# Final layer norm from a provisional mean of six tiles, with squares added on GpSimd

## What was changed

Before the last output tile TensorE sums the first six tiles into `ps[4]`. While the last tile is made, VectorE centres tiles 0 to 6 by that provisional mean, ScalarE squares them into RB, and GpSimd adds the squares of tiles 0 to 6 into `RB[:, 0, :]`. After the last tile it is centred and squared too; TensorE sums tiles 6 and 7 of RC (the first six sum to zero), which gives the shift d between the two means, and sums the squares. The variance is the mean square less d squared. VectorE subtracts d from tiles 0 to 5, GpSimd from tiles 6 and 7, ahead of the scaling. Apart from this, two pairs of semaphores (`wr_in` and `wdt_in`, `dt_full` and `cs_full`) become one each.

```diff
@@ tensor
             for i in range(KT):
                 e = PE_OUT + i
+                if i == KT - 1:
+                    pe.wait_ge(rsum_ok, KT - 3)
+                    mm(ps[4][:, :], ones[:, :], SQ[:, 1, :], start=True, stop=True).then_inc(mu_full, 1)
                 for last in range(2):
...
-            pe.wait_ge(rsum_ok, KT - 2)
-            mm(ps[4][:, :], ones[:, :], SQ[:, 1, :], start=True, stop=False)
-            pe.wait_ge(r_ok, KT)
-            mm(ps[4][:, :], ones[:, :], RA[:, KT - 1, :], start=False, stop=True).then_inc(mu_full, 1)
-            stats(ST_VAR, KT, 5)
+            pe.wait_ge(cen_ok, KT - 1)
+            mm(ps[2][:, :], ones[:, :], RC[:, KT - 2, :], start=True, stop=False)
+            pe.wait_ge(sq_used, ST_VAR + KT - 2)
+            mm(ps[5][:, :], ones[:, :], RB[:, 0, :], start=True, stop=False)
+            pe.wait_ge(cen_ok, KT)
+            mm(ps[2][:, :], ones[:, :], RC[:, KT - 1, :], start=False, stop=True).then_inc(mu_full, 1)
+            pe.wait_ge(sq_ready, ST_VAR + KT)
+            mm(ps[5][:, :], ones[:, :], RB[:, KT - 1, :], start=False, stop=True).then_inc(sq_used, 1)
@@ scalar
-            norm(7, ST_VAR, KT, 5, lambda k: RC[:, k, :], lambda k: act.wait_ge(cen_ok, k + 1), eps2)
+            act.wait_ge(x_lo, 16 + KT)
+            for k in range(KT):
+                act.wait_ge(cen_ok, k + 1)
+                A(RB[:, k, :], RC[:, k, :], ACT.Square).then_inc(sq_ready, 1)
+            act.wait_ge(d_ok, 1)
+            A(SQ[:, 1, :], SQ[:, 0, :], ACT.Square).then_inc(sq_ready, 1)
+            act.wait_ge(sq_used, ST_VAR + KT)
+            act.wait_ge(rinv_used, 7)
+            link(A(RINV[:, :], SQ[:, 1, :], ACT.Ln, bias=eps2))
+            A(RINV[:, :], RINV[:, :], ACT.Exp, scale=-0.5).then_inc(rinv_ok, 1)
@@ vector
+            def centre(k):
+
+                v.scalar_tensor_tensor(RC[:, k, :], ps[4][:, :], -1.0 / (D - 2 * P), RA[:, k, :], ALU.mult,
+                                       ALU.add).then_inc(cen_ok, 1)
...
-                if i >= 2:
+                if 2 <= i < KT - 1:
...
+                if i == KT - 1:
+                    dve.wait_ge(mu_full, 1)
+                    for k in range(KT - 1):
+                        centre(k)
                 state_out(i)
...
-            dve.wait_ge(mu_full, 1)
-            for k in range(KT):
-                v.scalar_tensor_tensor(RC[:, k, :], ps[4][:, :], -1.0 / D, RA[:, k, :], ALU.mult,
-                                       ALU.add).then_inc(cen_ok, 1)
-            dve.wait_ge(cen_ok, KT)
+            centre(KT - 1)
+            dve.wait_ge(mu_full, 2)
+            v.tensor_scalar(SQ[:, 0, :], ps[2][:, :], 1.0 / D, None, ALU.mult).then_inc(d_ok, 1)
+            dve.wait_ge(d_ok, 1)
+
+            def moved(k):
+
+                v.tensor_tensor(RC[:, k, :], RC[:, k, :], SQ[:, 0, :], ALU.subtract).then_inc(d_ok, 1)
+
+            moved(0)
+            dve.wait_ge(sq_ready, ST_VAR + KT + 1)
+            dve.wait_ge(sq_used, ST_VAR + KT - 1)
+            v.scalar_tensor_tensor(SQ[:, 1, :], ps[5][:, :], 1.0 / D, SQ[:, 1, :], ALU.mult,
+                                   ALU.subtract).then_inc(sq_used, 1)
+            for k in range(1, KT - 2):
+                moved(k)
+            dve.wait_ge(d_ok, KT - 1)
             dve.wait_ge(rinv_ok, 8)
             for k in range(KT):
+                if k >= KT - 2:
+                    dve.wait_ge(far_ok, k - KT + 3)
@@ gpsimd
+            for k in range(1, KT - 1):
+                pool.wait_ge(sq_ready, ST_VAR + k + 1)
+                if k > 1:
+                    pool.wait_ge(sq_used, ST_VAR + k - 1)
+                g.tensor_tensor(RB[:, 0, :], RB[:, 0, :], RB[:, k, :], ALU.add).then_inc(sq_used, 1)
+            pool.wait_ge(d_ok, 1)
+            pool.wait_ge(sq_ready, ST_VAR + KT)
+            for k in range(KT - 2, KT):
+                g.tensor_tensor(RC[:, k, :], RC[:, k, :], SQ[:, 0, :], ALU.subtract).then_inc(far_ok, 1)
```

More of the change, by code:

```diff
@@ L236, in build @@
         c_in = sem("c_in")
-        wr_in = sem("wr_in")
-        wdt_in = sem("wdt_in")
+        w_small = sem("w_small")
         rev_in = sem("rev_in")
@@ L283, in build @@
         lnm_ok = sem("lnm_ok")
-        dt_full = sem("dt_full")
+        heads_full = sem("heads_full")
         mod_ok = sem("mod_ok")
@@ L302, in build @@
         xbc_ok = sem("xbc_ok")
-        cs_full = sem("cs_full")
         cs_ok = sem("cs_ok")
@@ L327, in build @@
         mu_full = sem("mu_full")
+        d_ok = sem("d_ok")
+        far_ok = sem("far_ok")
         fin_ok = sem("fin_ok")
@@ L858, in _ @@
             stats_summed(ST_H2, KT, 2)
-            pe.wait_ge(wr_in, 16)
+            pe.wait_ge(w_small, 32)
             for k in range(KT):
@@ L1021, in _ @@
                 last.then_inc(acc, 1)
-            pe.wait_ge(wdt_in, 16)
+            pe.wait_ge(w_small, 32)
             pe.wait_ge(ev[0], PE_XT // 2 + 1)
@@ L1028, in _ @@
                               start=(k == 0), stop=(k == KT - 1))
-            last.then_inc(dt_full, 1)
+            last.then_inc(heads_full, 1)
             pe.wait_ge(xbc_ok, 12)
@@ L1069, in _ @@
                 last = mm(ps[1][:, 64 + c * 16:80 + c * 16], ones[:, :], adt_t[:, c, :], start=True, stop=True)
-            last.then_inc(cs_full, 1)
+            last.then_inc(heads_full, 1)
             c_times_b(0)
@@ L1279, in _ @@
             act.dma_start(ext_row[:, 255:640], rel_d[:, 0:385]).then_inc(rev_in, 16)
-            act.dma_start(w_r[:, :, :], wr_d).then_inc(wr_in, 16)
-            act.dma_start(wdt[:, :, :], wdt_d).then_inc(wdt_in, 16)
+            act.dma_start(w_r[:, :, :], wr_d).then_inc(w_small, 16)
+            act.dma_start(wdt[:, :, :], wdt_d).then_inc(w_small, 16)
             act.wait_ge(c_in, 32)
@@ L2066, in _ @@
                 x_turned(i)
-            dve.wait_ge(dt_full, 1)
+            dve.wait_ge(heads_full, 1)
             link(v.tensor_tensor(dt_t, ps[0][:, 0:64].rearrange("p (t h) -> p t h", t=TT),
@@ L2079, in _ @@
             lo(M_Z + 2)
-            dve.wait_ge(cs_full, 1)
+            dve.wait_ge(heads_full, 2)
             link(v.tensor_copy(cs_t, ps[1][:, 0:64].rearrange("p (t h) -> p t h", t=TT)))
```

## The computation

```python
def layer_norm(u, g, b):
    mu = jnp.mean(uf, axis=-1, keepdims=True)
    var = jnp.mean(jnp.square(uf - mu), axis=-1, keepdims=True)
    out = (uf - mu) * lax.rsqrt(var + NORM_EPS_2) * g + b

def second_block(...):
    ...
    mix = jnp.concatenate([y_att, y_ssm], axis=-1)
    out = jnp.einsum('bse,ed->bsd', mix, w_out[layer])
    x = layer_norm(alpha * x + out, ln_g[layer], ln_b[layer])
    return x
```

## Where the time went without the edit

| what | value |
|---|---|
| median of 3 runs | 1360.57 us (1356.29 to 1363.35) |
| time of the profiled execution | 1356.34 us |
| its span | 1354.6 us |
| TensorE busy | 1252.3 us (92%) |
| VectorE / ScalarE / GpSimd busy | 614.1 / 463.5 / 161.9 us |
| window 1320.90 to 1331.80, the last output tile | PE 10.90, DVE 2.77, ACT 0.00, POOL 0.00 us busy |
| window 1333.80 to 1341.80, centring, squares, sums | PE 6.57, DVE 4.87, ACT 5.03, POOL 0.00 us busy |
| window 1341.80 to 1345.80, the root | PE 1.14, DVE 0.00, ACT 3.86, POOL 0.00 us busy |

### Its profile

One profiled execution on the slowest core, in us unless ns is written; L12 is line 12 of the kernel. 1 busy time (PEld: TensorE's weight loads), 2 busy tenths in 40 slices (PEclk: granted clock), 3 DMA queues, 4 the chain that ended last, 5 costly groups with the idle time before them and its releaser, 6 DMA issues.

```text
span 1354.6 us, 17658 instructions
## 1 busy us (share of the span) xinstructions
PE 1252.3 (92%) x6932; PEld 887.1 (65%) x6932; DVE 614.1 (45%) x1103; ACT 463.5 (34%) x841; POOL 161.9 (12%) x128
## 2 busy tenths in 40 slices
PE   5799989999999889999989589999999999999996
PEld 1576556678887554444445178897557898787883
DVE  0654366554444453211111085324655745858544
ACT  3424226542222421111111161124563436555314
POOL 0300010000000000000000200601402056422000
PEclk9899999999999999999999879999999989999998
DMA  8565251013334379999999843321002312112301
GB/s 329 206 213 173 107 188 64 31 47 94 101 100 144 124 273 393 412 412 411 411 412 387 331 162 96 100 78 63 1 2 62 99 42 62 48 51 89 93 16 62
DMA packets 61777, 219.89 MB, mean 162 GB/s; under 512 B 6384, under 2 KB 6776, under 8 KB 61696
## 3 DMA queue, kind: packets, MB, share of 16 engines
q1 hardware_dynamic: 55440, 198.86, 40.5%
q10 hardware_dynamic: 3952, 11.52, 2.2%
q0 software_dynamic: 2304, 8.39, 1.7%
HBM read 203.52 MB, written 15.22 MB: 161 GB/s over the span
## 4 chain that ended last, share of the span: by engine, by line
PE 79%; DMA 7%; DVE 4%; ACT 4%; issue 4%; POOL 1%; SPq 0%; ACTq 0%; DVEq 0%; POOLq 0%
PE ps L630 12%; PE ps L631 12%; PE ps L632 12%; PE ps L915 7%; PE ps L896 4%; PE ps L936 4%; PE ps L725 3%; PE ps L748 3%; PE ps L735 2%; DMA ring<-in_w_moe 2%; PE ps L669 2%; PE ps L671 2%; PE ps L670 2%; PE ps L696 2%; PE ps L678 1%
## 5 line engine op out<-in xcount | busy, mean ns | idle before, releaser
L1571 DVE TENSOR_TENSOR ring_r<-ring,ring_r 128x1024 fp32r<-128x1024 f32 x116 | 147.4, 1274 | 208.8 <-ACT ring_r L1242 208.2
L1242 ACT ACTIVATE ring_r<-ring 128x1024 fp32r<-128x1024 f32 x116 | 121.2, 1052 | 207.7 <-PE ps L632 166.8
L630 PE MATMUL ps<-RB_r,ring_r 128*128 128x512 f32 x336 | 134.2, 399 | 8.9 <-DVE RG_r L1660 6.6
L632 PE MATMUL ps<-RB_r,ring_r 128*128 128x512 f32 x336 | 131.5, 391 | 0.0
L630 PE MATMUL ps<-RC_r,ring_r 128*128 128x512 f32 x224 | 91.7, 409 | 5.1 <-POOL RD_r L2293 4.1
L632 PE MATMUL ps<-RC_r,ring_r 128*128 128x512 f32 x224 | 88.3, 394 | 0.0
L631 PE MATMUL ps<-RD_r,ring_r 128*128 128x512 f32 x224 | 88.2, 394 | 0.0
L631 PE MATMUL ps<-RG_r,ring_r 128*128 128x512 f32 x224 | 88.0, 393 | 0.0
L630 PEld LDWEIGHTS ps<-RB_r,ring_r 128*128 128x128 f32 x336 | 63.5, 189 | 26.5 <-issue 10.0
L632 PEld LDWEIGHTS ps<-RB_r,ring_r 128*128 128x128 f32 x336 | 63.5, 189 | 13.7
L2286 POOL DMA_INDIRECT RC<-expert_rows,small x4 | 3.8, 957 | 572.8 <-DMA expert_rows<-RD 571.9
(11 more groups left out here) (416 smaller groups left out, 2577.6 us busy)
## 6 DMA issues: line engine op xcount, KB each, us to landing
ring<-in_w_moe SPq DMA_DIRECT2D x120, 512.0 KB, 15.4
ring<-in_w_post SPq DMA_DIRECT2D x68, 512.0 KB, 3.6
ring<-in_w_pre SPq DMA_DIRECT2D x48, 512.0 KB, 3.5
RE<-in_w_moe SPq DMA_DIRECT2D x44, 512.0 KB, 15.2
RF<-in_w_moe SPq DMA_DIRECT2D x40, 512.0 KB, 14.8
ring<-in_w_pre SPq DMA_DIRECT2D x16, 1024.0 KB, 7.1
expert_rows<-RD ACTq DMA_DIRECT2D x17, 512.0 KB, 6.8
ring<-in_w_pre SPq DMA_DIRECT2D x4, 2048.0 KB, 18.3
```

Source lines behind the costliest of these rows:

```text
L630: mm(out, part(m)[:, w], xh(k), start=first and k == 0, stop=False)
L632: ins = mm(out, remainder(m)[:, w], xh(k), start=False, stop=last and k == n_k - 1)
L1242: A(part(m), tile, ACT.Copy).then_inc(w_hi, 1)
L1571: v.tensor_tensor(remainder(m), arrival(m)[2], part(m).bitcast(F32), ALU.subtract).then_inc(w_split, 1)
```

## Forecast, written ahead of the run

One chain in the tail was taken to bound the kernel: moved tiles to 9.0 us plus the 0.86 us sum give 9.9 us instead of 14.0, saving 4.1 us, hence 1356.5 us, range 1351.5 to 1361.

## On the chip

The kernel needs nearly the same time, 0.31% less.

The changed kernel takes 1354.82 us as the median of 12 runs (1352.27 to 1360.33), the kernel before 1359.70 us in 12 runs beside them (1355.56 to 1364.49). The ratio is 0.9969, interval 0.9954 to 0.9984, which is a gain of 4.2 us (2.2 to 6.3) on 1359.70 us.

The account below looks back on a forecast made before the run.

Parts of the forecast that it names:

- within half a per cent: Whole kernel: the case that its time stays within half a per cent, chance 0.75, against faster 0.20 and slower 0.05.
- The merged semaphores: Two pairs of semaphores made one each: claimed to cost and give nothing.
- The sum ahead of the tile: TensorE, ahead of the last output tile: one sum of 0.86 us, delaying that tile's end to 1332.7.
- GpSimd's six adds of squares: Under the last tile: start near 1324.0, 1.6 to 1.7 us each, end near 1334.2, some 1.5 us after the tile.
- The prediction's main doubt: GpSimd's adds might stretch to 3 us beside a busy VectorE, end 7.8 us later and make the kernel 1364 us.
- the path behind the last tile: From the last tile's end: adds done 1.5 us, two sums 3.2, shift 4.0, square or first moved tile 4.7, variance 5.5.
- VectorE's five moved tiles: Behind the variance: five further moved tiles take 3.5 us, to 9.0 us after the last tile's end.
- a root on ScalarE: Beside VectorE's moved tiles: two table loads, logarithm and exponential end near 8.7 us after the last tile's end.

## Review

### Why the prediction was right, and which of its steps were off

Forecast were 1356.5 us, in a range of 1351.5 to 1361, a gain of 4.1 us, most likely within half a per cent. Measured were 1354.82 us, ratio 0.9969 (0.9954 to 0.9984), a gain of 4.2 us. The range also holds the time of the kernel before (1359.70 us), so to lie in it shows little; the trace of the tail tells more.

**The main cause: seven of eight tiles are centred and squared, and their squares added, under the last output tile.** From the end of that tile to the first scaled tile the trace has 14.01 us before and 9.53 us after; the new sum ahead of the tile costs 0.93 us. With the centring put back behind the last tile and all else as in the changed kernel, the stretch took 21.81 us and the kernel 1368.43 us, ratio 1.0061 to the kernel before. So the new form of the norm is no gain in itself; it pays because TensorE is busy for 10.9 us with the last tile while the other engines have little to do.

**The merged semaphores were said to cost and give nothing, and no effect was seen.** Merged alone in the kernel before they gave a ratio of 0.9997 (0.9978 to 1.0017); the norm's change without them gave 0.9956 (0.9939 to 0.9973).

**The sum ahead of the tile** was put at 0.86 us and cost 0.93 us.

**GpSimd's six adds of squares were sized too long.** The forecast took 1.6 to 1.7 us each from products elsewhere in the trace, and had them end 1.5 us after the last tile. They took 1.37 us in the mean and ended at 1334.97, 0.12 us after it. Their start was as forecast, 8.8 us ahead of the tile's end (forecast 8.7). The prediction's main doubt, that they would stretch to 3 us beside a busy VectorE, did not come true: beside the centrings, which read one operand from PSUM, they took 1.30 us. One add took 1.76 us; it started 0.08 us after a VectorE instruction that reads two SBUF operands (1330.27):

```profile
1326.02 1.30 POOL L2399 TENSOR_TENSOR RB<-RB 128x512 f32<-128x512 f32 x1 [75.16 <-ACT RB L1553]
...
1330.35 1.76 POOL L2399 TENSOR_TENSOR RB<-RB 128x512 f32<-128x512 f32 x1
```

**So the path behind the last tile was another than forecast.** The forecast let the end of the adds start it, with two sums behind them to 3.2 us after the tile's end. In the trace the adds are not in the chain: it goes through VectorE, which finishes the last tile and centres it (1334.95 to 1336.57), and then through the sum of that tile, which ends 2.91 us after the tile's end. Adds still shorter would have gained nothing here.

**VectorE's five moved tiles were sized too short, and this is the step that failed.** These are the subtractions of the shift from tiles 1 to 5. The forecast added 3.5 us for them, to 9.0 us after the tile's end, beside a root on ScalarE that ends near 8.7 us. They took 4.57 us. The forecast had costed each engine's subtractions as if it were alone. GpSimd's two ran from 1338.55 to 1341.99 at 1.77 and 1.71 us; the first two of VectorE's five took 1.09 and 1.75 us, and each ended 0.55 us after one of GpSimd's. With GpSimd's two left out the five took 3.09 us, the root ended last, and the first scaled tile came 8.39 us after the tile's end instead of 9.53. So VectorE lost 1.5 us where both engines read SBUF, and the chain 1.1 us.

The Trainium skill, page "SBUF — State Buffer", section "Who interferes with whom", says that a VectorE instruction with two SBUF inputs contends with a GpSimd instruction that reads SBUF, and that one with at most one SBUF input, outside the 2-port perf modes, does not. The trace agrees on both: a subtraction of VectorE with two SBUF inputs took 1.75 us against 0.69 us alone, while VectorE's instruction for the variance, which reads one operand from PSUM, took 0.69 us in the midst of GpSimd's first subtraction, and GpSimd's adds took 1.30 us beside the centrings.

By luck the errors nearly cancel. The shorter adds and the other path let the variance come at 5.0 us instead of 5.5, the moved tiles took 1.1 us more, and the stretch was 9.53 us against a forecast of 9.0. By the trace the tail gives 3.55 us, by the forecast 4.1, by the runs 4.2 (2.2 to 6.3); which of the three is nearest can't be told with executions that differ by 8 us among themselves.

### What to carry to other kernels

When a reduction at the end needs one more tile, centre the others on a provisional mean while that tile is still made, and correct by the shift (mean square less shift squared): the work then hides under the tile, which here took 4.5 us off a 14.0 us tail. Count what the new form costs as well: here one sum ahead of the tile (0.93 us), and the shift of each tile, which became the step that ends last. When an idle engine is to share such work, look at what its neighbour reads at that moment: five subtractions that take VectorE 3.09 us alone took 4.57 us while GpSimd did two. From these 3.09 us, with 0.60 us from one start to the next, VectorE alone would do all seven in about 4.3 us; this is an estimate that no run tried, but by it the sharing gained nothing.

### What the runs showed of the hardware that was not expected

Two engines that subtract from SBUF tiles at the same time do not merely slow each other a little: single VectorE instructions of 0.69 us took 1.09 and 1.75 us, each ending 0.55 us after an instruction of GpSimd, while the next ones, with GpSimd done, took 0.68 us.

A wait of TensorE can make its next work slower. With the centring behind the last tile TensorE did 0.68 us of work in one stretch of 3.0 us and 1.39 us in the next 5.3 us; its granted clock was 0.79 and then 0.50, the 1.2 GHz level. The sum of squares and the sum behind it then took 3.76 us at a granted clock of 0.53, against 2.23 us for the same two right behind the last tile at a granted clock of 1.00.
